# Moving the activation sums of a half chunk, with their split, to another place in both feed-forwards of a two-block transformer kernel

## The edit

On VectorE, `half_x_sums()` (ten small operations on 128x128 tiles) leaves its place ahead of `first_product()` and goes into `whole_block(0)`, behind `hidden_product`. ScalarE's high part of the result and VectorE's low part (`half_x_sums_lo()`) leave `first_block_of_hidden()` and go to the end of `whole_block(0)`, the latter just ahead of `hidden_lo(1)`. Of `whole_block` only the call with a plain integer, outside the loop, has them.

```diff
@@ ScalarE, first_block_of_hidden
                         if p == SUMMED_FIRST[0]:
                             x_sums_hi()
                             hidden_hi(0)
-                        if p == SUMMED_FIRST[1]:
-                            act.wait_ge(half_xs_made, 6 * (no + 1))
-                            nc.scalar.activation(half_xs_hi[:], half_xs[:], ACT.Copy).then_inc(half_xs_hi_ready, 1)
                         up_second_hi(u, p, 0)
@@ ScalarE, whole_block
                     hidden_silu(i)
                     next_first_quarter(u + 12, i + 1)
+                    if isinstance(i, int):
+                        act.wait_ge(half_xs_made, 6 * (no + 1))
+                        nc.scalar.activation(half_xs_hi[:], half_xs[:], ACT.Copy).then_inc(half_xs_hi_ready, 1)
@@ VectorE
                 splits(u0 + 6, 2, 2)
-                half_x_sums()
                 first_product()
@@ VectorE, first_block_of_hidden
                             up_second_lo(p, 0)
-                        if p == SUMMED_FIRST[1]:
-                            half_x_sums_lo()
                         first_sum(u, p, 0)
@@ VectorE, whole_block
                     hidden_product(i)
+                    if isinstance(i, int):
+                        half_x_sums()
                     first_sum(u + 12, 0, i + 1)
                     down_added(u + 8, i, 1)
...
                     up_first_lo(u + 12, 0, i + 1)
                     up_second_lo(0, i + 1)
+                    if isinstance(i, int):
+                        half_x_sums_lo()
                     hidden_lo(i + 1, bank=0)
```

## What the kernel has to compute

```python
def swiglu(x, w_gate, w_up, w_down):
    return (jax.nn.silu(x @ w_gate) * (x @ w_up)) @ w_down
...
        u = rmsnorm_2(h, ff1_pre_g[i])
        h = h + 0.5 * rmsnorm_2(swiglu(u, ff1_w_gate[i], ff1_w_up[i], ff1_w_down[i]), ff1_post_g[i])
...
        u = rmsnorm_2(h, ff2_pre_g[i])
        h = h + 0.5 * rmsnorm_2(swiglu(u, ff2_w_gate[i], ff2_w_up[i], ff2_w_down[i]), ff2_post_g[i])
```

## Where the time went without the edit

| | before |
|---|---|
| median of 3 runs | 2792.19 us (2790.67 to 2792.65) |
| the profiled execution | 2790.67 us, span 2788.9 us |
| TensorE matmuls busy | 2773.0 us, 99% |
| VectorE busy | 2293.7 us, 82% |
| ScalarE busy | 1501.8 us, 54% |
| granted TensorE clock, mean | 0.999 |
| chain that ended last | PE 97%, DVE 2%, DMA 1% |

### One profiled run, no edit

The page is one execution under the profiler, slowest core; times in us unless marked ns, Lnnn a source line. Parts: engine busy times, 40 slices in busy tenths (PEclk is TensorE's granted clock), DMA queues, the critical chain, the costliest instruction groups (busy, mean ns, idle before and its releaser), DMA issues.

```text
span 2788.9 us, 36083 instructions
## 1 busy us (share of the span) xinstructions
PE 2773.0 (99%) x13100; PEld 2316.3 (83%) x13100; DVE 2293.7 (82%) x2684; ACT 1501.8 (54%) x1785; POOL 14.5 (1%) x20
## 2 busy tenths in 40 slices
PE   9999999999999999999999999999999999999998
PEld 8888888888898888888888888888888888888887
DVE  6869766865565899999999977687799999999985
ACT  6544545554444555555555555755555555555564
POOL 0000000000000000000000000000000000000000
PEclk9999999999999999999999999999999999999999
DMA  7646355555545566666666658543566666666654
GB/s 251 204 156 201 106 181 186 194 188 174 167 151 197 181 205 205 199 196 208 199 201 200 208 162 267 181 153 134 194 200 201 198 200 203 200 196 206 214 186 159
DMA packets 279467, 530.74 MB, mean 190 GB/s; under 512 B 12224, under 2 KB 35920, under 8 KB 278848
## 3 DMA queue, kind: packets, MB, share of 16 engines
q1 hardware_dynamic: 278320, 527.02, 59.3%
q0 software_dynamic: 752, 2.04, 0.2%
q10 hardware_dynamic: 288, 0.20, 0.0%
HBM read 527.12 MB, written 2.10 MB: 190 GB/s over the span
## 4 chain that ended last, share of the span: by engine, by line
PE 97%; DVE 2%; DMA 1%; ACT 0%; issue 0%; SPq 0%; DVEq 0%; ACTq 0%
PE ps L867 19%; PE ps L868 19%; PE ps L870 17%; PE ps L1427 9%; PE ps L1425 9%; PE ps L1426 9%; PE ps L878 2%; PE ps L954 1%; PE ps L953 1%; PE ps L952 1%; PE ps L897 1%; PE ps L1133 1%; PE ps L898 1%; PE ps L902 1%; PE ps L1419 1%; PE ps L1113 1%
## 5 line engine op out<-in xcount | busy, mean ns | idle before, releaser
L2664 DVE TENSOR_TENSOR w_lo<-raw,w_hi 128x2048 fp32r<-128x2048 f32 (+4 forms) x301 | 661.5, 2207 | 186.3 <-ACT w_hi L1818 184.9
L1818 ACT ACTIVATE w_hi<-raw 128x2048 fp32r<-128x2048 f32 (+4 forms) x301 | 555.1, 1849 | 288.4 <-DMA raw<-in_ff_w_down 133.2
L867 PE MATMUL ps<-w_hi,x_hi 128*128 128x512 f32 (+4 forms) x1760 | 679.0, 386 | 2.3 <-ACT z L1851 1.0
L868 PE MATMUL ps<-w_lo,x_hi 128*128 128x512 f32 (+4 forms) x1760 | 669.5, 380 | 0.0
L870 PE MATMUL ps<-w_hi,x_lo 128*128 128x512 f32 (+4 forms) x1536 | 582.7, 379 | 0.0
L2359 ACT ACTIVATE w_hi<-raw 128x1024 fp32r<-128x1024 f32 x312 | 321.8, 1051 | 133.2 <-DMA raw<-in_ff_w_up 99.2
L867 PEld LDWEIGHTS ps<-w_hi,x_hi 128*128 128x128 f32 x1760 | 330.7, 188 | 63.2 <-issue 2.3
L868 PEld LDWEIGHTS ps<-w_lo,x_hi 128*128 128x128 f32 x1760 | 330.9, 188 | 58.5
L3544 DVE TENSOR_TENSOR w_lo<-raw,w_hi 128x1024 fp32r<-128x1024 f32 x312 | 373.8, 1221 | 3.3 <-ACT w_hi L2359 1.5
L870 PEld LDWEIGHTS ps<-w_hi,x_lo 128*128 128x128 f32 x1536 | 288.4, 188 | 53.5
L1425 PE MATMUL ps<-w_hi,x_hi 128*128 128x512 f32 x672 | 263.3, 392 | 0.0
(11 more groups left out here) (526 smaller groups left out, 3995.5 us busy)
## 6 DMA issues: line engine op xcount, KB each, us to landing
raw<-in_w_in SPq DMA_DIRECT2D x139, 1024.0 KB, 5.1
raw<-in_ff_w_gate SPq DMA_DIRECT2D x144, 512.0 KB, 3.7
raw<-in_ff_w_up SPq DMA_DIRECT2D x144, 512.0 KB, 3.7
raw<-in_ff_w_down SPq DMA_DIRECT2D x144, 512.0 KB, 4.6
raw<-in_w_out SPq DMA_DIRECT2D x45, 1024.0 KB, 5.1
raw<-in_ff_w_gate SPq DMA_DIRECT2D x16, 1024.0 KB, 5.1
raw<-in_ff_w_up SPq DMA_DIRECT2D x16, 1024.0 KB, 5.1
raw<-in_ff_w_down SPq DMA_DIRECT2D x16, 1024.0 KB, 5.1
```

The lines of the kernel that those rows point to most:

```text
L867: nc.tensor.matmul(o, x[0][:, k0 + c, s], hi[:, c, 0:width], start=first and c == 0, stop=False)
L868: nc.tensor.matmul(o, x[0][:, k0 + c, s], lo[:, c, 0:width], start=False, stop=False)
L1818: nc.scalar.activation(landed_part(w_hi, u, j), landed_part(raw, u, j), ACT.Copy).then_inc(hi_ready, 1)
L2664: V.tensor_tensor(landed_part(w_lo, u, j), landed_part(raw, u, j), landed_part(w_hi, u, j).bitcast(F32), ALU.subtract).then_inc(parts_read ...
```

## Expected

The prediction took TensorE, busy 99% of the span, to bound the stretch around the change. Zero gain plus 6.6 us in each of two feed-forwards gave 2792.2 + 13.2 = 2805.4 us, range 2801 to 2810 us.

## Timing with the edit

Change in run time: +0.74%.

| | before | after |
|---|---|---|
| median | 2791.43 us (4 runs, 2790.05 to 2792.65) | 2811.97 us (4 runs, 2808.17 to 2815.12) |
| ratio, 95% interval | | 1.0074 (1.0055 to 1.0091) |
| the profiled execution | 2790.67 us, span 2788.9 us | 2812.0 us, span 2810.2 us |
| TensorE matmuls busy | 2773.0 us | 2782.3 us |
| VectorE busy | 2293.7 us | 2293.3 us |

The change costs 20.5 us, 0.74%. VectorE's busy time is the same, as the work was only moved. TensorE's busy time is 9.3 us longer for the same 13,100 matmuls, and its mean granted clock is lower: besides waiting, it ran slower somewhere.

The account below looks back on a forecast made before the run.

Parts of the forecast that it names:

- the freed place gains nothing: At the feed-forward start, moving 2.76 us of sums and the 0.68 us low part frees an unawaited engine: gain zero.
- TensorE stands at two places: Before the last down quarter (1.9 us late) and before the loop (6.6 us late in all); two feed-forwards give 13.2 us.
- nothing is caught up later: In the loop TensorE is never starved, so none of the 6.6 us delay per feed-forward is recovered.
- The clock: After the idle stretch of about 4.6 us ahead of the loop, a granted-clock drop may raise the time; no size given.

Follow-up runs that it names:

- the kernel with neither long wait: The kernel after, with TensorE's low-part wait inside the loop before its first reader and the ten sums behind the bank-freeing addition: 2793.44 us, ratio 1.0009.

## Looking back

### Why the prediction was right in its direction and too low

The forecast was 2805.4 us, in 2801 to 2810; measured were 2811.97 us. The main cause of the loss is that TensorE, which had no slack, was held 13.4 us in the two feed-forwards by work that had been put behind other work in VectorE's fixed order, and then, in the profiled execution, lost 7.1 us more because its granted clock fell behind waits, 5.5 us of it behind the new ones.

- **That the freed place gains nothing: as forecast.** The sums and the low part left a stretch in which TensorE never waited for VectorE. TensorE has no wait in that stretch of either feed-forward, neither in the trace before nor after (940 to 1010 us and 2000 to 2060 us), so nothing could become shorter. With the work moved to the late stretch but neither long wait in it the kernel took 2793.4 us against 2791.1.
- **That TensorE stands at two places: as forecast.** The step was that the sums delay the addition that frees the bank of the last down quarter by 1.9 us, and that the low part, last in VectorE's order, holds TensorE ahead of the loop, together 6.6 us in each feed-forward, 13.2 us in all. The trace after has 1.95 us and 4.7 to 4.8 us by the starts of the matmuls, twice, 13.4 us in all. In the first feed-forward it went as the forecast said, with VectorE's idle time before the last addition used up. In the second the down quarter itself took 1.6 us longer at the lower clock, so that VectorE sat idle for 1.43 us and the low part came that much later still; the two waits kept their lengths, and the loss to the clock was passed on in full. With the sums alone put back, the first wait disappeared and 9.4 us of the second remained, and the kernel took 2805.6 us. With the wait moved to the first reader inside the loop, the second disappeared and the kernel took 2796.4 us.
- **That nothing is caught up later: as forecast.** The waits and the clock account for 20.9 us of a difference of 21.3 us between the spans.
- **The clock: the step that failed.** The forecast named a lower clock behind the long idle time as a way to come out higher, and put it into the sum with nothing and into the range with less than 5 us. It measured 7.1 us, a third of the whole loss; 1.6 us of them lie behind the wait near 1620 us, which is not new, and that the change brings these is not shown. Behind three of the four new waits matmuls start 0.43 us apart and not 0.227, for 3 to 6 us at a time. That idle time is the cause is shown by the kernel in which TensorE made useless products in the waits: clock 1.00 there, and 2805.1 us in place of 2812.0. That this is only 0.3 us from the forecast time is in part luck: the forecast added 13.2 us to 2792.2, and this kernel took 14.1 us more than the 2791.1 us of the kernel before beside it.
- **What the trace before could say of the clock.** The trace before has no place with a lowered clock in the middle of the kernel, and the longest wait in it is 1.7 us. The forecast had its own idle stretch of 4.6 us, 2.7 times the longest on record, so rows of before could not say that the clock holds. The range should have held a term for it on the one side where it can only add.

The Trainium skill says in *TensorE: Matmul & The Clock Gate*, section "Part 1: The HAM clock gate (the "warmup" mystery)", that the array's clock has an idle level of 1.2 GHz and a busy level of 2.4 GHz, with 426.7 ns between the starts of matmuls of 512 columns at the lower level. By that, the trace after agrees: the starts at 2110.65 and 2111.08 us are 0.43 us apart, and the granted clock is 0.50 from 2110 to 2114 us. For the upper level the same section gives 215.7 ns; here the matmuls of this kernel, each with its own weights, start 0.227 us apart, and the measurement decides.

### What to carry to other kernels

Where one engine is busy 99% of the span, ask of moved work not how long it is but behind what it is put in its engine's order, and who waits for it: a 0.68 us operation, put last in that order in each of the two feed-forwards while TensorE waited for it, cost 14.5 us. Put a wait just ahead of the first instruction that reads the data and not at a convenient place ahead of a loop; here that alone gave back 15.6 of 20.5 us. And add to each new idle time of TensorE what it costs at the lower clock afterwards: here each of four waits of 4.6 to 4.7 us was followed by another 1.4 to 2.6 us lost.

### What the runs showed of the hardware that was not expected

The clock falls behind idle times much shorter than the new one of 4.6 us too, and not each time. A wait of 1.8 us ahead of the last down quarter was followed by the lower clock in the first feed-forward of the kernel with the wait in the loop, and in the second of the kernel after, and not in the other feed-forward of either. The wait of 1.7 us near 1620 us, which all these kernels have, was followed by the lower clock in the kernel after (0.87 and 0.96 in two stretches of 10 us; by starts 1.6 us), by a clock under 1.00 in the two kernels with the wait in the loop and in the one with TensorE kept running too, and not in the kernel before and in the one with the sums put back. Such drops that come and go may be part of the spread of the runs: 7 us between the fastest and the slowest of four runs after the change, 2.6 us in five when TensorE was kept running in the new waits. But that is not shown: with the sums alone put back four runs lay within 1.4 us without any such filling, and ten runs of the kernel with neither long wait lay within 3.3 us. What decides in each case was not tried.
